# Second layer of a streaming encoder: VectorE's gate step of a tile in two parts, the second two projections later

**Trace summary.** One profiled execution on the slowest core, in us unless ns is written; L12 is line 12 of the kernel. 1 busy time (PEld: TensorE's weight loads), 2 busy tenths in 40 slices (PEclk: granted clock), 3 DMA queues, 4 the chain that ended last, 5 costly groups with the idle time before them and its releaser, 6 DMA issues.

```text
span 1645.4 us, 32286 instructions; the slowest of 8 cores (1622.8 to 1645.4 us)
## 1 busy us (share of the span) xinstructions
PE 1470.9 (89%) x10167; PEld 778.2 (47%) x10167; DVE 940.2 (57%) x2165; ACT 829.5 (50%) x1403; POOL 292.5 (18%) x551
## 2 busy tenths in 40 slices
PE   5788898989898998777899999999999999999983
PEld 2333444444344444333455655555555555555531
DVE  2645555555455554554666666666666666666652
ACT  3445565556555555443454555555545555444521
POOL 2312313131313132120011111111111111101000
PEclk9899999999999999787999999999999999999996
DMA  9737474747374638875234424333334333222232
GB/s 200 116 75 143 109 163 88 162 96 169 78 184 94 148 89 156 267 206 144 72 86 95 97 81 107 89 93 97 88 100 102 79 97 88 82 62 65 60 84 73
DMA packets 206807, 184.42 MB, mean 112 GB/s; under 512 B 160877, under 2 KB 172421, under 8 KB 205874
## 3 DMA queue, kind: packets, MB, share of 16 engines
q1 hardware_dynamic: 186498, 147.55, 34.9%
q0 software_dynamic: 20144, 34.81, 12.4%
HBM read 128.82 MB, written 50.79 MB: 109 GB/s over the span
## 4 chain that ended last, share of the span: by engine, by line
PE 70%; DMA 9%; DVE 9%; issue 5%; ACT 5%; POOL 0%; SPq 0%; DVEq 0%; ACTq 0%; POOLq 0%
PE pD L1563 25%; PE pD L726 11%; PE pD L1542 7%; PE pD L741 6%; PE pD L1573 6%; PE pD L734 4%; DMA mixedT<-att 4%; PE pN L1618 2%; PE pS L789 2%; DVE tA L1045 2%; DMA W<-w0in 2%; PE pS L1605 2%; PE pN L803 2%; DMA x1d<-xq 1%; DMA W<-h 1%
## 5 line engine op out<-in xcount | busy, mean ns | idle before, releaser
L1563 PE MATMUL pD<-W,hTa 128*128 128x512 bf16 (+1 forms) x1152 | 274.1, 389 | 0.5 <-DVE ysb L1091 0.5
L726 PE MATMUL pD<-W 128*128 128x512 bf16 x1024 | 247.1, 394 | 11.6 <-DVE W L1124 11.6
L1563 PE MATMUL pD<-W,hTb 128*128 128x512 bf16 x960 | 230.4, 390 | 0.0
L1180 DVE TENSOR_TENSOR ex<-ex,E 128x512 bf16<-128x512 bf16 (+2 forms) x156 | 74.9, 481 | 213.0 <-ACT ex L954 212.5
L954 ACT ACTIVATE ex<-pS 128x1024 bf16<-128x1024 f32 (+3 forms) x156 | 154.2, 989 | 67.2 <-PE pS L789 64.6
L1563 PEld LDWEIGHTS pD<-W,hTa 128*128 128x128 bf16 (+1 forms) x1152 | 112.9, 100 | 128.3 <-issue 14.1
L726 PEld LDWEIGHTS pD<-W 128*128 128x128 bf16 x1024 | 98.7, 101 | 138.1 <-issue 39.1
L741 PE MATMUL pD<-W,mixedT 128*128 128x512 bf16 x512 | 127.4, 401 | 21.0 <-DMA mixedT<-att 15.5
L1563 PEld LDWEIGHTS pD<-W,hTb 128*128 128x128 bf16 x960 | 94.5, 100 | 104.6 <-issue 9.4
L734 PE MATMUL pD<-W 128*128 128x512 bf16 x544 | 132.2, 390 | 10.1 <-DMA W<-h 6.3
L1573 PE MATMUL pD<-W,outT 128*128 128x512 bf16 (+1 forms) x528 | 131.0, 393 | 10.2 <-DMA outT<-outm 6.0
(11 more groups left out here) (200 smaller groups left out, 2246.5 us busy)
## 6 DMA issues: line engine op xcount, KB each, us to landing
xr<-xp SPq DMA_DIRECT2D x32, 512.0 KB, 5.6
xq<-xp SPq DMA_DIRECT2D x32, 512.0 KB, 5.8
x1d<-xq SPq DMA_DIRECT2D x32, 512.0 KB, 3.7
xr<-x1d SPq DMA_DIRECT2D x32, 512.0 KB, 4.3
xq<-x1d SPq DMA_DIRECT2D x32, 512.0 KB, 4.3
yp<-xq SPq DMA_DIRECT2D x32, 512.0 KB, 2.6
w1b<-w1in POOLq DMA_DIRECT2D x48, 256.0 KB, 5.3
W<-w1b POOLq DMA_DIRECT2D x6, 2048.0 KB, 15.4
```

Of the source, the lines that this page charges most:

```text
L726: i = e.matmul(out=out, lhsT=w[:, kc, c * 128:(c + 1) * 128], rhs=rhs[:, kc, :], start=kc == 0, stop=kc == 7)
L1180: e.tensor_tensor(out=x, in0=x, in1=t, op=ALU.mult).then_inc(*S["v_PT"].tick(s[1:]))
L1563: i = e.matmul(out=ring(s)[0:nt, :], lhsT=hT1(c)[:, kc, 0:nt], rhs=w[:, kc, :], start=kc == 0, stop=kc == 7)
```

**Old kernel.**

| what | us |
| --- | --- |
| median of 3 runs | 1644.33 (1640.55 to 1724.96) |
| profiled execution | 1646.97, slowest core's span 1645.4 |
| spans of the 8 cores | 1622.8 to 1645.4 |
| PE busy | 1470.9 (89%) |
| DVE busy | 940.2 (57%) |
| ACT busy | 829.5 (50%) |
| POOL busy | 292.5 (18%) |

**Task.**

```python
b = jnp.cumsum(lf, axis=-1)              # lf = log_sigmoid of the forget gate
inter = b + m[..., None]
m_t = jnp.maximum(inter, jnp.max(dmat, axis=-1))   # dmat = b_t - b_s + ig_s, causal
a = jnp.exp(inter - m_t)
s = jnp.einsum('bhtd,bhsd->bhts', q, k) * jnp.exp(dmat - m_t[..., None])
num = a[..., None] * jnp.einsum('bhvk,bhtk->bhtv', C, q) + jnp.einsum('bhts,bhsv->bhtv', s, v)
den = a * jnp.einsum('bhk,bhtk->bht', n, q) + jnp.sum(s, axis=-1)
h = num / jnp.maximum(jnp.abs(den), jnp.exp(-m_t))[..., None]
g = b[..., -1:] - b + ig
m_new = jnp.maximum(b[..., -1] + m, jnp.max(g, axis=-1))
decay = jnp.exp(b[..., -1] + m - m_new)
wgt = jnp.exp(g - m_new[..., None])
C_new = decay[..., None, None] * C + jnp.einsum('bhsv,bhsk->bhvk', v * wgt[..., None], k)
```

**Patch.** The step `g2` of a tile is two steps, `g2a` and `g2`. `g2a` stands 2 projections behind the gate projection, where `g2` stood, and holds VectorE's four scans, the copy of the running maximum, the sum and the maxima per chunk. `g2` stands 4 projections behind it and holds VectorE's scan of the maxima and the subtractions. ScalarE's part is unchanged and belongs to `g2`, so it moves by two projections too. Between the two lie the second half of v and the first half of an output projection. For tile 0 the two steps stay side by side.

```diff
--- before.py
+++ after.py
@@ -402,7 +402,7 @@
         if kind in DENSE:
             passed()
         if kind == "gate" and s[1] != 0:
-            for n, name in ((1, "g1"), (2, "g2"), (8, "gT"), (9, "g4")):
+            for n, name in ((1, "g1"), (2, "g2a"), (4, "g2"), (8, "gT"), (9, "g4")):
                 after(n, (name, s[1]))
         elif kind == "k" and s[2] == 1:
             after(1, ("kT", s[1]))
@@ -495,6 +495,7 @@
     yield
     put(("g1", 0))
     yield
+    put(("g2a", 0))
     put(("g2", 0))
     put(("ws", "z"))
     yield
@@ -1798,7 +1799,7 @@
                             q.wait_ge(*S["pe_S"].at("gT", tile_before(r)))
                         e.tensor_scalar(out=AC[:, 0, 0:n], in0=ring(("gate", r))[32:36, 0:n], scalar1=bgc[32:36, :], scalar2=None,
                                         op0=ALU.add).then_inc(*S["v_m"].tick("ig", r))
-                    elif kind == "g2":
+                    elif kind == "g2a":
                         r = s[1]
                         cs = tile_chunks(r)
                         nch, nt = len(cs), rows_of(cs[0])
@@ -1819,6 +1820,12 @@
                         e.tensor_tensor(out=AC[:, 0, 0:n], in0=AC[:, 0, 0:n], in1=AC[:, 1, 0:n], op=ALU.add).then_inc(*S["v_m"].tick("c", r))
                         q.wait_ge(*S["v_m"].now())
                         e.tensor_reduce(out=gmx[:, 0:nch], in_=AC[:, 0, 0:n].rearrange("p (j t) -> p j t", t=nt), axis=AX.X, op=ALU.max).then_inc(*S["v_m"].tick("gmax", r))
+                    elif kind == "g2":
+                        r = s[1]
+                        cs = tile_chunks(r)
+                        nch, nt = len(cs), rows_of(cs[0])
+                        n = nch * nt
+                        m0 = par(r)
                         q.wait_ge(*S["v_m"].now())
                         e.tensor_tensor_scan(out=mall[:, m0, 1:1 + nch], data0=gmx[:, 0:nch], data1=AC[:, 1, 0:n].rearrange("p (j t) -> p j t", t=nt)[:, :, nt - 1],
                                              initial=mall[:, m0, 0:1], op0=ALU.max, op1=ALU.subtract).then_inc(*S["v_m"].tick("m", r))
```

**Estimate beforehand.** TensorE was taken to bound the second layer; over eight tiles, 4 us of shorter idle plus 16 us of clock gave 20 us, less a little for new waits: 1628 us expected, range 1620 to 1643.

**Effect.** Change in run time: -1.1%.

| | before | after |
| --- | --- | --- |
| median, us | 1644.26 | 1627.03 |
| ratio of the runs | | 0.9885, 95% interval 0.9837 to 0.9933 |
| span of the slowest core in the profile | 1645.4 | 1621.3 |
| spans of the 8 cores | 1622.8 to 1645.4 | 1598.2 to 1621.3 |
| mean granted clock of the cores | 0.943 to 0.950 | 0.952 to 0.960 |

The kernel became faster by 1.15% (0.7% to 1.6%). One of the four runs of each kernel fell in a slower state of the chip (1725.0 and 1809.4 us); it is in the medians, and the ratio is taken without it. The cores' spans in the profiled executions fell by 21.0 us on average (1632.5 to 1611.5 us).

A forecast was written before the change was run, and what follows sets the result against it.

The forecast's parts named there:

- TensorE bounds the second layer: Second layer: TensorE is the limit, its one recurring wait being for accumulators VectorE must empty, 16.2 us in all.
- this wait comes eight times, once per gate step: TensorE's accumulator wait in the state update: eight times, about 2.0 us each, once per tile of gates.
- VectorE's product would no longer wait for ScalarE's square: VectorE's product with gpost, which waited 0.81 us for ScalarE's square of the first output half, can start at once.
- GpSimd's power would then limit the chain: Small op behind GpSimd's power starts near 1356.06 instead of 1356.53, so the accumulator-freeing update comes 0.5 us sooner.
- the layer norm's statistics would start when they did: VectorE in the gate step: no instruction is taken out ahead of the layer norm's statistics, so their start is unchanged.
- the clock would stay: TensorE's matmuls behind the wait: if 1.55 us idle counts like 1.42, full speed, about 2 us per tile back.
- 16 of the forecast 20 us: Clock's part over eight tiles, 16 us; the shorter idle gives 4 us, all that remains if the clock still drops.
- The way to slower: ScalarE's decay factors come late, TensorE's gate transposes wait: 2 us more per tile, 1660 us; over 2% slower had 0.03.
- The larger term: Slow matmuls behind TensorE's wait won back by the clock: about 2 us a tile, 16 us in all.
- the slow pair of updates: Last two state-update matmuls of a chunk, counted in the some 3.9 us one gate step costs TensorE.
- some 4 us for new waits of TensorE: Deduction from the 20 us sum: a little that new waits take back, leaving 1628 us.

**Why the prediction was right.**

The cause of the gain. Once per tile TensorE had to wait 2.03 us for VectorE to empty an accumulator, and behind 51 of 56 such waits (seven tiles, eight cores) its clock fell to 1.2 of 2.4 GHz, for some 3.4 us behind 38 of them and some 6.8 us behind 13. The change made the wait 1.37 us, and the clock then stayed at full height. With ScalarE's two exponentials moved behind the square of the first output half, and VectorE's step left whole, the kernel took 1629.2 us, against 1627.0 for the whole change and 1644.3 before (1641.8 in the rounds of that run): ScalarE's place in the order is what mattered, not the division of VectorE's step that the change is named after. With that step divided and ScalarE's part left in place it took 1644.6 us, no gain.

Point by point:

- That TensorE bounds the second layer, with the accumulators as its one recurring wait, held: the stretch between the first and the last of the eight gate steps, seven tiles, became 15.9 us shorter (701.9 to 685.9 us), 2.3 us a tile.
- That this wait comes eight times, once per gate step, did not hold. Seven of the eight stand beside a gate step. The eighth stands in the chunk of the sample, with no gate step beside it, and on core 4 it took 1.93 us before and 1.94 us after.
- That VectorE's product would no longer wait for ScalarE's square held: 0.81 us of waiting before, none after. That GpSimd's power would then limit the chain, so that only 0.5 us of the 0.8 count, held too: the small operation behind it now waits 0.24 us for GpSimd, and with ScalarE's part moved alone TensorE's wait was 1.55 us, the length that had been worked out.
- One more step missed: that the layer norm's statistics would start when they did. With the whole change TensorE's wait was 1.37 us and not 1.55. From the first half of v leaving its bank to the first statistic VectorE took 6.90 us before (1346.41 to 1353.31 on one core) and 6.71 us after (1305.71 to 1312.42). Between dependent operations on 4 partitions VectorE has gaps of about 0.1 us, and the second half of v now fills them in one place. It is worth 0.2 us a tile, and it fell in favour of the forecast: in the seven-tile stretch the whole change saved 15.9 us, and ScalarE's part alone 14.3 us.
- That the clock would stay was the step on which 16 of the forecast 20 us hung, and it rested on one row, a wait of 1.42 us with fast matmuls behind it. It held: behind none of the 56 waits of 1.36 to 1.38 us did the granted clock fall, and behind none of the 56 of about 1.55 us with ScalarE's part moved alone; it fell behind 51 of the 56 waits of 2.03 us before. Two runs show that the gain goes through the idle time and the clock and not through the order itself. With TensorE kept busy by 18 useless matmuls in the wait of the kernel before, the update started as far behind the projection as before, and the kernel took 1627.5 us. With 0.67 us of useless sums on VectorE in the kernel after, the wait was 2.01 to 2.04 us in 48 of 56 cases and about 2.4 us in the others, and the kernel took 1642.7 us.
- The way to slower, decay factors too late for the gate transposes, didn't come: ScalarE's exponentials end at 1313.7 and the transposes start at 1318.8, with no wait.

The sum, by what was measured. Keeping TensorE busy in the wait of the kernel before gave back 11.0 us in seven tiles, 1.6 us a tile: that is the clock's share. The other 4.9 of the 15.9 us, 0.7 us a tile, are the shorter wait itself (2.03 to 1.37 us). The forecast had about 2.0 us a tile for the clock and 0.5 us for the wait, so the first was too large and the second too small. The larger term was taken from one gate step, in which the eight matmuls behind the wait took 3.55 us; over all 56 they took 3.15 us on average before and 1.89 us after. It also counted the slow pair of updates as won back, which took 0.72 us before and 0.66 us after.

That the forecast of 1628 us came within 1 us of the 1627.0 measured is in part luck. It multiplied by eight where seven tiles gained, and from the 20 us so reached it took off some 4 us for new waits of TensorE that no row showed and that did not come in the seven tiles. Another 2.7 us of the gain in the cores' spans lie behind the last gate copy, and 2.4 us ahead of the first; what brings these is not shown.

On the clock, the Trainium skill, page "TensorE: Matmul & The Clock Gate", section "HAM oscillation — how this bites in real kernels", describes a matmul kernel that waits some 3 to 5 us for a DMA ahead of each group of matmuls, and in which each group then starts at the low clock. The trace agrees that a recurring wait brings this on again and again, behind 51 of 56 waits before. It differs in size and in moment: here 2.03 us of waiting were enough, and the clock fell between the end of the wait and 1.6 us behind it, so that the first matmuls often still ran at full clock. The same page, section "Architectural detail: the array is 16× 32×32, not 1× 128×128", says that ScalarE and VectorE work strictly in order. The trace agrees here as well: before, on core 4, ScalarE stood idle for 5.20 us for the gate values, and for the last 3 us of them the output half that it had to square behind them was ready in its bank.

**What to carry to other kernels.**

When an engine works through one list of steps, ask at each long wait what stands behind it in the list that is ready now and that another engine needs: that is worth moving, even if the waiting engine is half idle. Price a TensorE wait by the matmuls behind it as well as by its own length; here 0.67 us of idle time was worth 2.3 us a tile, and some two thirds of it (11.0 of 15.9 us) were also to be had by keeping TensorE busy in the wait. And when a change moves two engines' work at once, time each move alone before the gain is credited to the one that the change is named after.

**What the runs showed of the hardware.**

- The clock's answer to idle time wasn't a steady function of its length. Behind waits of 1.36 to 1.56 us it fell in 0 of 112; behind 2.03 us before in 51 of 56; behind 2.51 us with VectorE's step divided alone in 51 of 56; but with VectorE held up by useless sums in only 21 of 48 behind 2.01 to 2.04 us, and in 8 of 8 behind about 2.4 us. TensorE had been busy with projections ahead of all of them. In the sample's chunk, where matmuls of 32 columns stood ahead of a wait of 1.93 to 1.94 us, it fell on 8 of 8 cores before and on 7 of 8 after.
- How long it stayed down varied as well: over the 9 us from a wait's end the mean granted clock before was 0.81 behind 38 waits (some 3.4 us at half), 0.62 behind 13 (some 6.8 us) and 1.00 behind 5. With VectorE held up it was 0.62 behind 25 and 1.00 behind 27, so that the mean loss per tile came near that of before (1.6 us of clock against 2.0) although fewer waits lost anything. What picks the one or the other stays open. The moment of a wait may count beside its length: before, on core 4, six falls in a row, from 948.73 to 1460.73 us, came 102.40 us apart each, while the waits came 102.2 to 102.5 us apart, and the change also made a tile 2.3 us shorter. No run moved a wait in time without changing its length.
- A VectorE operation on 4 partitions costs its columns all the same: before, on core 4, a sum of 4x512 elements took 0.68 us and a product of 128x512 elements 0.69 us, and two added sums of 4x256 elements held the next operation up by 0.67 us.
